# Pooled rows read back at steps 6 and 8 of the attention stage, their halves made from step 57, pool projection at steps 67 to 70

## The edit

The two reads of the pooled rows are issued at steps 6 and 8. DH tile f is made at step 57 + f and DL's prompt columns one step later, each after the scores of the prompt's head f; DL's columns of the new tokens are made in one operation at step 65, after the last key score. The load of the pool weights waits for one page fewer, ScalarE's copy of them stands at step 65, and the projection at steps 67 to 70. The first load of `w_out` gets the wait for the last page.

```diff
-POOL_STEP = N_CHUNK + 5
+POOL_STEP = N_CHUNK + 3
+HALF_STEP = N_CHUNK - NCH + 1
@@ SyncE
-                if g in (3 * NCH, 4 * NCH):
+                if g in (NCH - 2, NCH):
                     sp.wait_ge(d_kept, 16 * NPOOL)
-                    n = g // NCH - 3
+                    n = g // NCH
                     f = NPOOL // 2 * n
                     sp.dma_start(dback[:, f:f + NPOOL // 2, :].rearrange("p f n -> p (f n)"),
                                  d_keep[:, f * NT:(f + NPOOL // 2) * NT]).then_inc(d_back[n], 16)
                 if g == N_CHUNK:
-                    sp.wait_ge(kt_turned, 2 * DB * NPG)
+                    sp.wait_ge(kt_turned, 2 * (DB * NPG - 1))
                     slot(S_POOL, 0, wpool_v)
                 if g == N_CHUNK + 2:
+                    sp.wait_ge(kt_turned, 2 * DB * NPG)
                     slot(S_OUT, 1, columns(wout_v, 0))
@@ TensorE, pool_up
-                    pe.wait_ge(df_low, NPOOL)
+                    pe.wait_ge(df_low, NPOOL + 1)
@@ ScalarE
-                for f in (2 * (g - N_CHUNK - 1), 2 * (g - N_CHUNK - 1) + 1):
-                    if 0 <= f < NPOOL:
-                        if f % 4 == 0:
-                            act.wait_ge(d_back[f // 4], 16)
-                        nc.scalar.activation(DH[:, f, :], dback[:, f, :], ACT.Copy).then_inc(df_high, 1)
-                if g == N_CHUNK + 2:
+                f = g - HALF_STEP
+                if 0 <= f < NPOOL:
+                    if f % 4 == 0:
+                        act.wait_ge(d_back[f // 4], 16)
+                    act.wait_ge(p_scored, 4 * f + 4)
+                    nc.scalar.activation(DH[:, f, :], dback[:, f, :], ACT.Copy).then_inc(df_high, 1)
+                if g == N_CHUNK + 1:
                     act.wait_ge(raw_in[0], 16 * (S_POOL // 2 + 1))
                     nc.scalar.activation(pool_wh[:, :], raw[:, 0, :], ACT.Copy).then_inc(high_ready, 1)
@@ VectorE
-                for f in (2 * (g - N_CHUNK - 1), 2 * (g - N_CHUNK - 1) + 1):
-                    if 0 <= f < NPOOL:
-                        dve.wait_ge(df_high, f + 1)
-                        v.tensor_tensor(DL[:, f, :], dback[:, f, :], DH[:, f, :].bitcast(F32), ALU.subtract
-                                        ).then_inc(df_low, 1)
+                f = g - HALF_STEP - 1
+                if 0 <= f < NPOOL:
+                    dve.wait_ge(df_high, f + 1)
+                    dve.wait_ge(p_scored, 4 * f + 4)
+                    v.tensor_tensor(DL[:, f, 0:SEQ], dback[:, f, 0:SEQ], DH[:, f, 0:SEQ].bitcast(F32), ALU.subtract
+                                    ).then_inc(df_low, 1)
+                if f == NPOOL - 1:
+                    dve.wait_ge(k_scored, DB * N_SCORE)
+                    v.tensor_tensor(DL[:, :, SEQ:NT], dback[:, :, SEQ:NT], DH[:, :, SEQ:NT].bitcast(F32), ALU.subtract
+                                    ).then_inc(df_low, 1)
```

## The computation

```python
def pool_mixer(up, prefix, pos, w_pool, s_pool):
    ...
    for g, w in enumerate(POOL_WINDOWS):          # 2, 4, 8, 16
        s = c[:, P + 1:P + 1 + T, sl] - c[:, P + 1 - w:P + 1 - w + T, sl]
        ...
        means.append(s / cnt)
    mean = jnp.stack(means, axis=2)
    d = (mean - up.astype(jnp.float32).reshape(B, T, POOL_GROUPS, POOL_GW)).astype(up.dtype)
    y = jnp.einsum('btgc,gcd->btgd', d, w_pool).reshape(B, T, POOL_WIDTH) * s_pool
    return y, ext[:, -P:]

def block(x, pos, pool_prefix, attn_fn, g_mix, w_in, w_pool, s_pool, w_out, g_ffn, w_gate, w_up, w_down):
    h = rmsnorm(x, g_mix)
    up, q, k, v, qi, ki, wi = mix_inputs(h, w_in, pos)
    y_pool, pool_state = pool_mixer(up, pool_prefix, pos, w_pool, s_pool)
    y_attn = attn_fn(q, k, v, qi, ki, wi)
    x = x + jnp.concatenate([y_pool, y_attn], axis=-1) @ w_out
    h2 = rmsnorm(x, g_ffn)
    x = x + (jax.nn.silu(h2 @ w_gate) * (h2 @ w_up)) @ w_down
    return x, k, v, ki, pool_state
```

## The kernel as it stood

| | before |
|---|---|
| median of 3 runs | 2963.75 us (2963.35 to 2965.25) |
| profiled execution | 2961.79 us, its span 2959.9 us |
| TensorE matmul busy | 2885.6 us (97%) |
| VectorE busy | 1773.1 us (60%) |
| ScalarE busy | 945.4 us (32%) |
| GpSimd busy | 345.7 us (12%) |
| mean granted TensorE clock | 0.992 of full speed |
| bytes moved by DMA | 421.93 MB, mean 143 GB/s |

### One profiled run, no edit

The page is one execution under the profiler, slowest core; times in us unless marked ns, Lnnn a source line. Parts: engine busy times, 40 slices in busy tenths (PEclk is TensorE's granted clock), DMA queues, the critical chain, the costliest instruction groups (busy, mean ns, idle before and its releaser), DMA issues.

```text
span 2959.9 us, 58191 instructions
## 1 busy us (share of the span) xinstructions
PE 2885.6 (97%) x23619; PEld 2758.7 (93%) x23619; DVE 1773.1 (60%) x2340; ACT 945.4 (32%) x1340; POOL 345.7 (12%) x137
## 2 busy tenths in 40 slices
PE   8999999999999998998999999999999999999998
PEld 7998599999877777998999999999999999999998
DVE  6655398698554443127877777777777742323344
ACT  4222222211244443224333333343333321212133
POOL 2333433333100002331000000000000000000000
PEclk9999999999999999999999999999999999999999
DMA  7223434333499997532323333333333253333332
GB/s 234 72 71 78 122 87 110 95 92 100 163 391 406 401 405 266 158 105 69 102 100 115 107 101 111 112 101 105 117 101 102 93 155 103 111 102 113 116 119 94
DMA packets 400474, 421.93 MB, mean 143 GB/s; under 512 B 12232, under 2 KB 351545, under 8 KB 398321
## 3 DMA queue, kind: packets, MB, share of 16 engines
q1 hardware_dynamic: 385717, 407.86, 42.0%
q10 hardware_dynamic: 12548, 7.65, 0.8%
q0 software_dynamic: 2048, 4.20, 0.5%
HBM read 384.83 MB, written 35.06 MB: 142 GB/s over the span
## 4 chain that ended last, share of the span: by engine, by line
PE 90%; DMA 5%; DVE 2%; SPq 1%; issue 1%; ACT 1%; POOLq 0%; POOL 0%; DVEq 0%; ACTq 0%
PE PS L1286 33%; PE PS L835 28%; PE PS L1316 19%; DMA kpage<-in_cache_k 4%; PE PS L1109 3%; PE PS L1136 1%; PE PS L1170 1%; PE PS L900 1%; PE PS L973 1%; PE PS L1194 0%; PE PS L1130 0%; PE PS L1097 0%; PE PS L1150 0%; DVE MC L2264 0%; PE PS L1076 0%
## 5 line engine op out<-in xcount | busy, mean ns | idle before, releaser
L1286 PE MATMUL PS<-MC,hl 128*128 128x288 f32 x7392 | 986.4, 296 | 6.7 <-DVE hl L2170 4.3
L1286 PEld LDWEIGHTS PS<-MC,hl 128*128 128x128 f32 x7392 | 984.7, 189 | 8.0 <-DVE hl L2170 4.5
L1316 PE MATMUL PS<-GHL,w2hl 128*128 128x288 f32 x4224 | 564.4, 296 | 4.7 <-DVE GHL L2364 4.7
L1316 PEld LDWEIGHTS PS<-GHL,w2hl 128*128 128x128 f32 x4224 | 563.3, 189 | 5.7 <-DVE GHL L2364 5.7
L835 PE MATMUL PS<-HH,wh 128*128 128x288 f32 (+1 forms) x2112 | 462.0, 301 | 6.6 <-DVE HL L1848 3.8
L835 PE MATMUL PS<-HH,wl 128*128 128x288 f32 (+1 forms) x2112 | 454.1, 297 | 0.0
L835 PE MATMUL PS<-HL,wh 128*128 128x288 f32 (+1 forms) x2112 | 454.0, 297 | 0.0
L1630 ACT ACTIVATE hl<-fraw 128x1024 fp32r<-128x1024 f32 x264 | 280.0, 1061 | 465.5 <-PE PS L1286 350.0
L767 POOL TENSOR_TENSOR wl<-raw,wh 128x2048 fp32r<-128x2048 f32 x66 | 304.4, 4611 | 600.3 <-ACT wh L1353 586.6
L2170 DVE TENSOR_TENSOR hl<-fraw,hl 128x1024 fp32r<-128x1024 f32 x264 | 326.9, 1238 | 77.8 <-ACT hl L1630 71.9
L835 PEld LDWEIGHTS PS<-HH,wh 128*128 128x128 f32 (+1 forms) x2112 | 339.8, 188 | 15.2 <-issue 12.6
(11 more groups left out here) (215 smaller groups left out, 2319.6 us busy)
## 6 DMA issues: line engine op xcount, KB each, us to landing
kpage<-in_cache_k SPq DMA_DIRECT2D x128, 512.0 KB, 7.7
vpage<-in_cache_v SPq DMA_DIRECT2D x128, 512.0 KB, 7.4
raw<-in_w_in SPq DMA_DIRECT2D x50, 1024.0 KB, 5.7
fraw<-in_w_gate SPq DMA_DIRECT2D x22, 2048.0 KB, 8.1
fraw<-in_w_up SPq DMA_DIRECT2D x22, 2048.0 KB, 8.0
w2raw<-in_w_down SPq DMA_DIRECT2D x64, 704.0 KB, 4.8
raw<-in_w_out SPq DMA_DIRECT2D x16, 1024.0 KB, 6.0
h_keep<-sg SPq DMA_DIRECT2D x22, 576.0 KB, 2.8
```

Source lines behind the costliest of these rows:

```text
L1286: last = nc.tensor.matmul(out, weights[:, w, k * P:(k + 1) * P], MC[i][:, h, k, :], start=(i in (0, 1, 3, 4) and k == 0 and w + h == 0), s ...
L1316: last = nc.tensor.matmul(pair(t)[:, n, :], w2hl[t % 2][:, w, f * P:(f + 1) * P], GHL[q % 2][:, h, f, n * HALF:(n + 1) * HALF], start=(f = ...
```

## Forecast, written ahead of the run

Full DMA was taken to bound the key stretch, and a chain of TensorE, page landings and pool eviction the tail. Reads 3.5 plus tail 6.5 less halves 0.3 gave 9.7 us saved: 2954.0 us, range 2949.5 to 2959.0.

## On the chip

Change in run time: -0.33%.

| | before | after |
|---|---|---|
| median | 2963.78 us (2961.77 to 2965.52, 7 runs) | 2954.16 us (2952.12 to 2954.80, 7 runs) |
| profiled execution, its span | 2961.79 us, 2959.9 us | 2954.31 us, 2952.4 us |
| TensorE matmul busy | 2885.6 us | 2883.2 us |
| bytes moved by DMA | 421.93 MB | 421.93 MB |

The ratio after to before is 0.9967, with a 95% interval of 0.9957 to 0.9977: faster by 9.6 us. DMA moves the same bytes, and TensorE runs the same 23,619 matmuls, but is busy 2.4 us less with them.

What follows compares the result with a forecast made beforehand.

Steps and rivals of the forecast that it cites:

- DMA bounds the key stretch, so bytes taken from it save time: Key stretch, about 820 to 1115 us: DMA engines full at 409 GB/s, share 1.02, and TensorE runs out of pages.
- Of the 5.8 us that the reads' bytes cost at 409 GB/s, 3.5 come back: Reads moved to steps 6 and 8: 2.36 MB meet partly free engines, so 3.5 us saved, not 5.8.
- 162 GB/s of room over ten to fifteen microseconds: Steps 6 and 8, about 801 and 812 us: spare DMA rate for the moved reads, counted as 3.5 us saved.
- The first pool tile waits for the weights' halves, until about 1131.4 us: Tail, step 67: pool work starts once the pool weights' low half comes, 4.5 us behind the high, near 1131.4.
- The copy of the weights' high half: Tail: pool_wh, 1.90 us long, started at 1127.92 before, comes about a microsecond early, at 1125.
- The output projection gets a new bound, GpSimd's low half of its first weights: End of tail: GpSimd's 4.58 us waits for value page 123, used near 1150.6; output projection starts at 1155.3.
- TensorE waits 5.45 us for a value page, and pool work fills part of that: Tail: TensorE waits 5.45 us for a value page; pool work at step 67 fills part of it.
- The tail saves 6.5 us: After the last key: output projection starts at 1155.3 in place of 1162.09, counted as 6.5 us saved.
- the count: Tail: pool work from near 1131.4, value page 123 used near 1150.6, output projection at 1155.3.
- The halves cost 0.3 us in the key stretch: Steps 57 to 65: halves cost ScalarE and VectorE time that they have; 0.3 us charged.
- The path to a slower kernel: Eight halves steps delay key copies about 1.4 us each, 11.4 in all; reads return nothing; 2968.7 us; no separate chance.

## Looking back

### Why the prediction was right

The change made the kernel 9.6 us faster, 2963.78 to 2954.16 us (ratio 0.9967, 0.9957 to 0.9977); the forecast was 9.7 us and 2954.0. The main causes are two, which act on different stretches. First, the pool projection stands two steps earlier, where TensorE had waited for value pages, and its evictions no longer stand between the attention stage and the output projection. With the projection alone put back to its old steps, the tail (from the last key turn to the output projection) was 47.4 us, as against 41.5 with the whole change and 47.0 before. Second, 2.36 MB of reads left a stretch in which DMA is full for one in which it had room. With the reads alone moved, the key stretch (from the first to the last turn of a key page) took 330.4 us in place of 333.9.

Nearly half of the tail's gain came in a way that the prediction does not name. Before, TensorE idled 4.14 us for a value page and then worked for 6.00 us at the 1.2 GHz level: its matmuls of the tail were busy 36.03 us, at a mean granted clock of 0.93. After, they took 33.45 us at 1.00. With the projection put back the clock was 0.93 again, and they took 35.28 us. The idle time itself fell by only 2.9 us. The two can't be priced apart: with the whole change but the reads the clock was low for 3.41 us of the tail, and the tail was only 0.4 us longer than with the whole change, as there was less to wait for.

Point by point:

- **DMA bounds the key stretch, so bytes taken from it save time: right.** With all of the change but the reads, the stretch took 334.4 us, no less than the 333.9 before. Both traces show DMA at 397 to 407 GB/s there, in windows of 40 us from 840 to 1080 us. The page "DMA: Bandwidth & Descriptors" of the Trainium skill (section "Where 436 GB/s comes from") puts the ceiling of the ports into SBUF at 435 GB/s, and has transfers from HBM bound below that, at about 358 GB/s a core. The rates here are 6 to 9% below the first figure and above the second, and the measurement decides. The clock isn't the cause in this stretch: it was low for 3.41 us behind the first read at its old place and at 1.00 behind the second, and the two places got shorter by 2.8 and 2.4 us.
- **Of the 5.8 us that the reads' bytes cost at 409 GB/s, 3.5 come back: right in size.** The two traces show 4.3 us, the kernel with the reads alone 3.5, and putting the reads back into the changed kernel 4.8. Divided by key pages, the two traces show 5.3 us saved where the reads were (pages 48 to 72) and 1.8 paid where they now are (pages 0 to 32). With a quarter of the bytes read early, those first pages took 75.6 us, as with none (75.5) and not 77.3. How 3.5 was worked out from 162 GB/s of room over ten to fifteen microseconds isn't stated, so its closeness is partly luck.
- **The first pool tile waits for the weights' halves, until about 1131.4 us: right.** In the time of the trace before, that is 16.3 us after the last key turn, and 16.3 us is what was measured (1129.96 less 1113.7); in the chain the tile follows GpSimd's 4.5 us for the pool weights' low half. Step 67 was thus not free to start when TensorE got there: it idled 1.15 us for this. The copy of the weights' high half was said to come about a microsecond earlier, yet entered at 1125 in place of 1127.92 us; the 2.9 us of the number, and not the words, fit what was measured, 3.1 us.
- **The output projection gets a new bound, GpSimd's low half of its first weights: right.** The operation took 4.54 us and ended at 1155.16; the projection started at 1155.20. The value products of the last step, themselves held up 1.04 us by their page, ended at 1154.40, so this new wait cost at most 0.8 us on TensorE.
- **TensorE waits 5.45 us for a value page, and pool work fills part of that: misread in size.** 5.45 us is the time of one page from issue to landing, and TensorE waited 0.13 us for that page. It had waited 4.14 us for the page ahead of it. In the kernel after, no single idle time of TensorE in the tail is longer than 1.38 us, so that the wait was filled is right.
- **The tail saves 6.5 us: the mis-sized term.** It saved 5.5 us in the two traces, and 5.1 in the kernel with all but the reads changed. The forecast start of the output projection, 1155.3 us against 1162.09, would even be 6.8 us; the sum has 6.5. The gate was placed rightly, but from the first pool tile to the end of value page 123 took 20.6 us (1129.96 to 1150.55) and not the 19.2 of the count (1131.4 to 1150.6). Between them stand small waits: 0.54 us for value page 117, 0.26 us at 1135.41 and 0.96 us at 1141.25 for VectorE's eviction of an earlier pool tile. ScalarE's copy of the tiles at step 68 stood behind its copy of the first output weights, which had waited 3.95 us for a load. The count isn't broken down, so which of these it lacked isn't known, and which would shorten the tail if removed wasn't tried.
- **The halves cost 0.3 us in the key stretch: too small to see.** The stretch was 329.6 and 330.8 us with the halves in its last steps and 330.4 with them left in the tail; its last part, from key page 72 on, was 145.7 us in the kernel after and 146.1 before. The path to a slower kernel, 1.4 us on each of eight steps, did not show. ScalarE and VectorE had the time: from 1080 to 1110 us they were busy 17.3 and 17.6 of 30 us with the halves, 13.4 and 14.8 without.
- **Moving the halves out of the tail saves nothing by itself.** With halves and pool weights early but the projection late, T was 47.4 us. The early halves are needed for a start at step 67, as the first pool tile waits for all of them: before, the last was made at 1137.05 us, 21.9 us after the last key turn. Early projection with late halves wasn't run.

The two misses in size, 0.8 us too little for the reads and 1.0 us too much for the tail, nearly cancel, and the low clock, nearly half of the tail's gain, stands in the forecast only unnamed, within the 1162.09 us from which it counts. That the total came within 0.2 us is luck.

### What to carry to other kernels

Where a stage is bound by DMA, look for the stretch ahead of it in which the engines aren't yet full, and pull in whatever doesn't depend on the stage: 2.36 MB that cost 5.3 us among the last pages cost 1.8 there. Preparing operands early buys nothing until the work that uses them is moved too; put that work into the steps where TensorE waits for loads (here a wait of 4.14 us and 6.83 us of half clock went together), and leave the last steps with work that has no eviction behind it. When one wait ahead of the next phase is taken away, work out which stands behind it (here 4.54 us of GpSimd, tied to a buffer of the old stage), as it sets how much of the gain is kept.

### What the runs showed of the hardware

One VectorE subtraction with both inputs in SBUF took 4,348 ns in the kernel before where its seven fellows took about 750. It began at 1130.70 us, while GpSimd's subtraction of the pool weights ran (1129.90 us, 4.53 us long). Kernel before, the line that makes DL:

```profile
L2137 DVE TENSOR_TENSOR DL<-dback,DH x8: 744/750/4348, 1125.5 to 1136.3; 128x576 fp32r<-128x576 f32 x8
```

Kernel after, where these end before GpSimd starts:

```profile
L2141 DVE TENSOR_TENSOR DL<-dback,DH x8: 684/686/692, 1090.6 to 1121.4; 128x512 fp32r<-128x512 f32 x8
```

The page "SBUF — State Buffer" of the Trainium skill (section "SBUF: two separate sides") says that a VectorE operation with two SBUF inputs and a GpSimd operation that reads SBUF take a shared pair of ports by an exclusive lock, so that the later one waits out the earlier. The trace agrees: it ended at 1130.70 + 4.35 = 1135.05 us, some 0.6 us after GpSimd's end at 1134.43 (1129.90 + 4.53). It cost nothing here, as that subtraction wasn't on the chain before, and its going isn't a cause of the gain. The pool evictions, which read one input from PSUM, took 1.54 us for two beside a GpSimd operation (at 1148.10 and 1148.12 us of the kernel before) and 1.54 us for two without one (at 1153.43 us).
